# Prompt scores on half-array tiles, and a split ring with a new order for the compression blocks

**Profile.** One profiled execution on the slowest core, in us unless ns is written; L12 is line 12 of the kernel. 1 busy time (PEld: TensorE's weight loads), 2 busy tenths in 40 slices (PEclk: granted clock), 3 DMA queues, 4 the chain that ended last, 5 costly groups with the idle time before them and its releaser, 6 DMA issues.

```text
span 545.9 us, 12830 instructions
## 1 busy us (share of the span) xinstructions
PE 526.0 (96%) x5198; PEld 475.2 (87%) x5198; DVE 331.4 (61%) x840; ACT 241.7 (44%) x561; POOL 156.9 (29%) x257
## 2 busy tenths in 40 slices
PE   6899999999999999989989999999999999999995
PEld 4899999999899999887987876767788999999995
DVE  4543222479698784685474588587863477763466
ACT  6534424534531422241232778677774432223334
POOL 0005843033513544545000065664364000000000
PEclk9899999999999999999999999999999999999998
DMA  8526662347535373886322167563554534406104
GB/s 303 203 79 199 198 235 78 135 129 251 199 98 193 108 226 116 256 306 199 150 79 78 40 154 190 141 165 87 156 138 103 157 116 137 134 1 194 40 6 161
DMA packets 59789, 81.05 MB, mean 148 GB/s; under 512 B 7825, under 2 KB 49233, under 8 KB 59218
## 3 DMA queue, kind: packets, MB, share of 16 engines
q1 hardware_dynamic: 48320, 49.97, 29.9%
q0 software_dynamic: 10688, 29.14, 17.4%
q10 hardware_dynamic: 722, 1.12, 0.6%
HBM read 65.23 MB, written 8.13 MB: 134 GB/s over the span
## 4 chain that ended last, share of the span: by engine, by line
PE 89%; DVE 5%; DMA 2%; issue 2%; ACT 1%; POOL 0%; DVEq 0%; ACTq 0%
PE m L1723 61%; PE so L2021 4%; PE so L2030 3%; PE so L1894 2%; PE so L1897 2%; PE so L1895 2%; PE m L1807 2%; PE so L1933 2%; DMA U<-in_ck_cmp,cmp_rows 1%; PE so L1871 1%; PE so L1981 1%; PE t L1859 1%; DVE w_lo L1307 1%; PE t L1749 1%; PE so L2007 1%
## 5 line engine op out<-in xcount | busy, mean ns | idle before, releaser
L1723 PE MATMUL m<-h_hi,w_hi 128*128 128x272 f32 x448 | 132.7, 296 | 1.1 <-DVE za L1420 0.8
L1723 PE MATMUL m<-h_hi,w_lo 128*128 128x272 f32 x448 | 129.2, 288 | 0.0
L1723 PE MATMUL m<-h_lo,w_hi 128*128 128x272 f32 x448 | 128.7, 287 | 0.0
L1723 PE MATMUL m<-w_hi,h_hi 128*128 128x256 f32 (+2 forms) x360 | 105.0, 292 | 2.4 <-issue 1.9
L1723 PE MATMUL m<-w_lo,h_hi 128*128 128x256 f32 (+2 forms) x360 | 102.9, 286 | 0.0
L1723 PE MATMUL m<-w_hi,h_lo 128*128 128x256 f32 (+2 forms) x360 | 102.8, 286 | 0.0
L1307 DVE TENSOR_TENSOR w_lo<-raw,w_hi 128x1024 fp32r<-128x1024 f32 (+2 forms) x62 | 71.0, 1154 | 42.4 <-ACT w_hi L1044 38.5
L1723 PEld LDWEIGHTS m<-h_hi,w_hi 128*128 128x128 f32 x448 | 84.3, 188 | 13.5 <-issue 10.2
L1000 POOL DMA_DIRECT2D U<-p_turn x108 | 58.2, 547 | 103.5 <-DVE p_turn L1629 102.1
L1723 PEld LDWEIGHTS m<-h_lo,w_hi 128*128 128x128 f32 x448 | 84.5, 189 | 0.0
L1723 PEld LDWEIGHTS m<-h_hi,w_lo 128*128 128x128 f32 x448 | 84.5, 189 | 0.0
(11 more groups left out here) (300 smaller groups left out, 903.1 us busy)
## 6 DMA issues: line engine op xcount, KB each, us to landing
raw<-in_w_in SPq DMA_DIRECT2D x36, 512.0 KB
U<-in_x_p SPq DMA_DIRECT2D x8, 512.0 KB, 5.3
raw<-in_w_o SPq DMA_DIRECT2D x8, 512.0 KB
U<-p_turn POOLq DMA_DIRECT2D x54, 64.0 KB, 2.6
U<-p_turn SPq DMA_DIRECT2D x42, 64.0 KB, 2.8
raw<-in_w_in SPq DMA_DIRECT2D x8, 256.0 KB
raw<-in_w_pa SPq DMA_DIRECT2D x8, 256.0 KB
raw<-in_w_pb SPq DMA_DIRECT2D x4, 512.0 KB
```

What stands on the lines that cost most here:

```text
L1723: ins = mm(out, lhs(a, k), rhs(b, k), start=(k == 0 and a + b == 0), stop=(k == n - 1 and a == 1))
```

**Starting point.**

| | before |
|---|---|
| median of 3 runs (lowest to highest) | 545.41 us (544.33 to 547.66) |
| the profiled execution: time, span | 547.66 us, 545.9 us |
| granted TensorE clock, mean | 0.993 |
| TensorE busy | 526.0 us (96%) |
| VectorE busy | 331.4 us (61%) |
| ScalarE busy | 241.7 us (44%) |
| GpSimd busy | 156.9 us (29%) |
| chain that ended last, by engine | PE 89%, DVE 5%, DMA 2%, issue 2%, ACT 1% |
| chain, the score matmuls (line 2021) | 4% |

**Task.**

```python
def compress(rows, params):                      # 32 rows of 64 per block, a block every 16 rows
    w1, b1, w2, b2 = params
    ...
    blocks = rows[:, idx].transpose(0, 1, 3, 2, 4).reshape(B, n_cmp, G, CMP_BLOCK * dh)
    return jax.nn.gelu(blocks @ w1 + b1) @ w2 + b2

# prompt queries against the selected and the window keys, 128 queries at a time
s = jnp.einsum('bqgjd,bgqnkd->bgjqnk', q5, kg)
...
s = jnp.einsum('bqgjd,bkgd->bgjqk', q5, kw)
```

**Patch.** The ring's six slots become three for raw rows and three for turned rows; the transpose reads one and writes the other, so a raw slot is fetched anew once it has been turned. In the order, three blocks of a chunk are turned in the chunk before and the fourth behind the first block's low part; the low and high parts, and the four `ln2` steps, move with that. The score step drops the loop over the query halves: one matmul has 64 contracted rows and 128 queries. (`x_turned` counts transposes, `xt_lo_done` low parts, `hid_sum` finished hidden layers.)

```diff
-    extra = {3: [("ln", NT), ("lnr",)], 6: [("sp", 2), ("sp", 3), ("ln2", 4)],
+    extra = {3: [("ln", NT), ("lnr",)], 4: [("ln2", 0)], 6: [("sp", 2), ("sp", 3), ("ln2", 4)],
...
     order += [("w1hi", 0)]
-    turn(5)
+    turn(3)
     main(3)
     order += [("hid", 0), ("w1lo", 0)]
+    turn(1)
     for c in range(1, NCH):
         behind = [("hidl", c - 1)] if c - 1 in PAIRS else []
         if c == 5:
-            order += behind
+            order += behind + [("sp", 0), ("w1hi", 1), ("ln2", 1), ("w1lo", 1), ("ln2", 2), ("ln2", 3), ("hid", 5), ("kc", 4), ("sp", 1)]
             turn(1)
-            order += [("sp", 0), ("w1hi", 1), ("ln2", 1), ("w1lo", 1)] + four("xh", 6) + [("hid", 5), ("kc", 4), ("sp", 1), ("ln2", 2)]
             main(1)
             continue
-        order += (four("xh", c) if c != 6 else []) + behind
+        order += [("xh", c, n) for n in range(3)] + behind + [("xl", c, 0)]
+        turn(1)
+        order += [("xh", c, 3)]
...
-        order += [("part", s, 0, KD)] + four("xl", c) + [("kc", c - 1), ("hidh", c)]
-        turn(2)
-        if c in (4, 6):
-            order.append(("ln2", 0 if c == 4 else 3))
+        order += [("part", s, 0, KD)] + [("xl", c, n) for n in range(1, 4)] + [("kc", c - 1), ("hidh", c)]
+        turn(3)
         order += ([s] if c != 7 else []) + [x for x in after if x not in (("ln", NT), ("lnr",))] + extra.get(c, [])
-        turn(2)
...
-RING = 6
+RING = 3
...
-        ring = U[:, 8200:11272].rearrange("p (r c) -> p r c", r=RING)
+        ring = U[:, 8200:9736].rearrange("p (r c) -> p r c", r=RING)
+        xt_f = U[:, 9736:11272].rearrange("p (r c) -> p r c", r=RING)
...
                 if t >= RING:
-                    _, before, m = TURNS[t - RING]
-                    if before in PAIRS:
-                        pool.wait_ge(xt_lo_done, 4 * PAIRS.index(before) + m + 1)
-                    else:
-                        pool.wait_ge(hid_sum, before + 1)
+                    pool.wait_ge(x_turned, t - RING + 1)
...
-                    v.transpose(ring[:, k % RING, :], ring[:, k % RING, :]).then_inc(x_turned, 1)
+                    if k >= RING:
+                        c = TURNS[k - RING][1]
+                        if c in PAIRS:
+                            dve.wait_ge(xt_lo_done, 4 * PAIRS.index(c) + TURNS[k - RING][2] + 1)
+                        else:
+                            dve.wait_ge(hid_sum, c + 1)
+                    v.transpose(xt_f[:, k % RING, :], ring[:, k % RING, :]).then_inc(x_turned, 1)
...
-                    if u == 0 and jj == 0:
-                        pe.wait_ge(s_exp, NQ)
-                    for c in range(2):
-                        for g in range(G):
-                            k = J * u + 2 * jj + g
-                            if k >= 3 and c == 0:
-                                pe.wait_ge(p_masked, k - 2)
-                            r, q = slice(64 * g, 64 * g + 64), slice(i * P + 64 * c, i * P + 64 * c + 64)
-                            ins = mm(S[k % 3][64 * c:64 * c + 64, 0:n], qT[r, 2 * jh + jj, q], kT[r, y, 0:n], start=True, stop=True)
-                            if c:
-                                ins.then_inc(p_scored, 1)
+                    for g in range(G):
+                        k = J * u + 2 * jj + g
+                        if k >= 3:
+                            pe.wait_ge(p_masked, k - 2)
+                        if k == 0:
+                            pe.wait_ge(s_exp, NQ)
+                        r = slice(64 * g, 64 * g + 64)
+                        mm(S[k % 3][:, 0:n], qT[r, 2 * jh + jj, tok(i)], kT[r, y, 0:n], start=True, stop=True).then_inc(p_scored, 1)
```

More of the change, by code:

```diff
@@ L262, in turn @@
         order.extend(itertools.islice(turns, count))
-    def four(kind, c):
-        return [(kind, c, n) for n in range(4)]
     order += [("w1hi", 0)]
-    turn(5)
+    turn(3)
     main(3)
     order += [("hid", 0), ("w1lo", 0)]
+    turn(1)
     for c in range(1, NCH):
@@ L729, in in_blocks @@
         def in_blocks(c, n):
-            return ring[:, TURN_AT[c, n] % RING, :].rearrange("p (k i) -> p k i", i=32)
+            return xt_f[:, TURN_AT[c, n] % RING, :].rearrange("p (k i) -> p k i", i=32)
         def last_of(name):
@@ L1867, in _ @@
                         pe.wait_ge(hid_ready, c - 1)
-                    x = ring[:, k % RING, :].rearrange("p (r g e m) -> p r e g m", r=4, g=G, e=2)
+                    x = xt_f[:, k % RING, :].rearrange("p (r g e m) -> p r e g m", r=4, g=G, e=2)
                     for j in range(16):
```

**Forecast.** TensorE was taken to bound the kernel in both changed places, so only its busy time and waits count. From 545.4 us, 1.0 for the compression and 0.4 for the scores came off: 544.0 us, range 538.5 to 549.5.

**Effect.** Change in run time: +1.6%.

| | before | after |
|---|---|---|
| median (lowest to highest), 5 runs each | 545.06 us (544.33 to 547.66) | 552.67 us (552.19 to 555.86) |
| ratio after / before, 95% interval | | 1.0156 (1.0133 to 1.018) |
| the profiled execution: time, span | 547.66, 545.9 us | 550.91, 549.2 us |
| TensorE busy | 526.0 us | 526.3 us |

The kernel became 1.6% slower, 7.6 us by the medians, outside the forecast range of 538.5 to 549.5 us. TensorE's busy time is the same; what grew is the time between its work, and some work ran at a lower clock. The spans of the two profiled executions differ by 3.3 us only. The execution of before had two delays that that of after had not: its first projection groups ended 1.8 us later, and a sample score step (line 1933) took 1.9 us longer.

A forecast was written before the change was run, and what follows sets the result against it.

The forecast's parts named there:

- The scores' streaming time: Prompt scores: two half-height, full-width matmuls stream at 1.64 ns a column like four quarters, so steps stay near 17 us.
- 1 us won in the compression: Compression hidden layers: earlier casts let ScalarE reach the gelu sooner, cutting TensorE's waits of 1.0 and 0.7 us; 1 us won.
- The order of VectorE's other work shifts, but it has slack: Compression stage: VectorE's other steps change order, but its free time absorbs this; no time was put on it.
- The chain of the fourth block (subtraction, transpose, cast), covered by a partial group: Compression: a new chain with a first matmul behind it stands against the gain, covered by a partial group; no separate size.
- The raw blocks are fetched earlier: Compression: earlier fetches and three of four blocks turned a chunk ahead let ScalarE cast during the previous chunk's low products.

**Why the prediction failed.**

The kernel went from 545.06 to 552.67 us, ratio 1.0156 (1.0133 to 1.018); forecast were 544.0 us and no change that matters. The main cause, shown by runs, is the new order of steps in VectorE's queue in the compression stage, which VectorE takes in order. With the score step put back alone the kernel still took 553.26 us (1.0138). When three layer norm steps were put back as well and one transpose of each chunk was moved behind the projection group's VectorE steps, it took 547.62 us (1.0048). So 0.90% of the time, 4.9 us, hung on those places in the order. By the intervals of the two ratios that holds to about 0.3% either way, an estimate. The norm steps put back without the transpose had won nothing (1.0136), so with them in place the transpose alone was worth 0.88%.

- **The scores' streaming time: right.** The prediction held that two matmuls on half-height, full-width tiles take as long as four on quarters. A step of 512 columns took 1.13 us in place of 1.09, the slope stayed at 1.64 ns a column, and the new score step alone cost 0.9 us (1.0016). Forecast was a gain of 0.4 us inside a span of 1.6 us either way, so the sign was off and the size small. The Trainium skill, "TensorEngine Tiling (Array Packing)", Tiling Modes, says that tiles work in parallel; the trace agrees for quarters and for halves alike (four matmuls of 512 columns in 1.09 us, two in 1.13 us), which is why fewer, larger tiles won nothing.
- **1 us won in the compression: wrong.** It was to come from TensorE's waits for the gelu. In the profiled executions they were 1.0 and 0.7 us before and 0.5 us after, but 1.3 us in another execution with the same compression code as after, so no gain is shown. Against it, the same stage became 5.8 us longer from the first hidden layer to the sample scores.
- **"The order of VectorE's other work shifts, but it has slack": the step that failed.** VectorE was 78% busy in that stage, and that share was read as slack. An engine's free time does not help an instruction that stands behind another in its queue. In the changed kernel two norm steps stood ahead of a transpose, which put off the compression's chunk 6 (its seventh of ten), and TensorE waited 2.41 us; with the norm steps back it waited 0.97 us there. But putting them back won nothing over the whole kernel (553.83 us), since a transpose that waited 4.04 us for its rows then stood ahead of a norm step, and TensorE waited 3.6 us for that one.
- **The chain of the fourth block (subtraction, transpose, cast), covered by a partial group: not covered.** It delayed chunk 2 by 0.8 us, and with six ring slots and the mended places of the other steps 0.8 us of waiting were left ahead of chunk 6. In the whole it was small all the same: that kernel took 545.83 us (1.0014), so the chain and the earlier casts together cost 0.7 us.
- **"The raw blocks are fetched earlier": wrong.** A slot is freed earlier in its own life, but there are three raw slots in place of six, and a fetch goes out only three turns ahead. The one for the fourth block of chunk 3 went out 22.6 us behind the first hidden layer, in place of 19.1 us. Its rows were there 6.4 us later, and TensorE waited 1.2 us for the cast behind them. With the mended order, three raw slots took 547.62 us and six slots turned in place took 545.83 us, or 0.34%.
- **What was not in the sum at all: the clock.** Behind the wait of 2.41 us the granted clock was 0.50, and the chunk's high products took 5.46 us in place of 4.15 us. So 1.3 us of the loss are no wait of anyone.

In ratios the loss of the kernel with the old score step, 1.38%, splits into 0.90% for the places in VectorE's order, 0.34% for the short ring and 0.14% for the fourth block's chain with the earlier casts. These are differences between four ratios in a row, so they add up by construction; the one check is that 1.38% and the 0.16% of the new score step measured alone give 1.54% of the 1.56%. The split also depends on the way taken: with the order of the change kept, six slots turned in place in place of the split ring won 0.55% (1.0138 to 1.0083). That late rows cost more where a transpose stands ahead of other work would fit this, but is argued.

What stays open: the third transpose was not moved with the norm steps left in their new places; and how much of the 0.90% is clock, beyond the 1.3 us that one chunk shows. That the 0.04 us of a score step are the longer weight load (186 ns in place of 132 ns) is argued, not shown.

**What to carry to other kernels.**

When steps are reordered, walk each engine's queue in its new order and ask of every instruction what it may wait for and who stands behind it. An instruction that waits for a DMA belongs behind everything that a busy engine needs soon, even when its own engine is a quarter idle. Freeing a buffer sooner is not the same as fetching sooner: count how many fetches lie ahead of their use. And a stall of a few microseconds on TensorE is to be priced with the half clock behind it.

**What the runs showed of the hardware.**

- An idle stretch of 2.41 us on TensorE, after work at the full 2.4 GHz, was followed by a granted clock of 0.50 (1.2 GHz) until about 3 us later; matmuls of 256 columns then started 0.21 us apart in place of 0.12 us. Waits of 2.25 and 2.42 us in two other kernels were followed by half clock too, waits of 1.2 and 1.5 us were not (granted clock 1.00 behind them).
- A VectorE transpose that waited 4.04 us for rows fetched by DMA held up the norm step queued behind it, and by it TensorE, which waited 3.6 us.
- An indirect fetch issued at 129.5 us, for one 128 x 512 block, had landed at 135.9 us, with the DMA engines busy all the time (share 0.92 to 1.09 from 130 to 136 us).
- Plain float32 matmuls on two 64 x 128 tiles and on four 64 x 64 tiles took the same 1.64 ns a column for the same scores; the fuller tile cost 0.04 us more for each pair.
